# Three passes over the queries instead of two, with the first gathered tile chosen by itself

**Profiler page.** One profiled execution on the slowest core, in us unless ns is written; L12 is line 12 of the kernel. 1 busy time (PEld: TensorE's weight loads), 2 busy tenths in 40 slices (PEclk: granted clock), 3 DMA queues, 4 the chain that ended last, 5 costly groups with the idle time before them and its releaser, 6 DMA issues. The chain is left out here.

```text
span 3240.9 us, 45890 instructions
## 1 busy us (share of the span) xinstructions
PE 3062.9 (95%) x16376; PEld 2044.6 (63%) x16376; DVE 2435.2 (75%) x5411; ACT 1342.0 (41%) x3420; POOL 1335.7 (41%) x1040
## 2 busy tenths in 40 slices
PE   7999899899999999999899988997899999999998
PEld 3466478766666666666344555786666666666664
DVE  6884459889899887877721265498898999788777
ACT  3232112686665655500211153125776655555200
POOL 0000000557675776766200000004666767766653
PEclk9999999999999999999999989998999999999999
DMA  9510252889999999999812011527999999999999
GB/s 313 182 53 27 97 208 74 318 319 404 409 409 396 407 409 408 409 409 409 337 59 84 28 44 39 182 79 259 326 383 409 409 392 407 409 408 409 409 409 354
DMA packets 282970, 931.22 MB, mean 287 GB/s; under 512 B 31836, under 2 KB 32492, under 8 KB 282232
## 3 DMA queue, kind: packets, MB, share of 16 engines
q0 software_dynamic: 147840, 536.96, 42.2%
q1 hardware_dynamic: 134904, 391.34, 31.9%
HBM read 921.87 MB, written 6.32 MB: 286 GB/s over the span
## 5 line engine op out<-in xcount | busy, mean ns | idle before, releaser
L773 PE MATMUL psum<-hT,mod 128*128 128x256 f32 x4096 | 960.7, 389 | 11.1 <-ACT big L1269 9.3
L773 PEld LDWEIGHTS psum<-hT,mod 128*128 128x128 f32 x4096 | 776.2, 194 | 131.5 <-issue 31.1
L1279 ACT ACTIVATE levels<-key_numbers,hT 128x128 bf16<-128x128 f32 x1792 | 567.2, 389 | 176.1 <-PE psum L826 139.6
L1995 DVE SCALAR_TENSOR_TENSOR tmp<-w,small,tmp 128x1024 f32<-128x1024 f32 x339 | 435.6, 1285 | 91.4 <-DMA w<-in_peer_up,tmp 40.1
L2186 POOL DMA_INDIRECT w<-in_peer_u,tmp x172 | 240.4, 1398 | 559.8 <-DVEq L1781 447.4
L1975 DVE CUSTOM_DVE_ANT_0 w<-w,hn 128x1024 f32<-128x1024 f32 x342 | 409.5, 1224 | 73.0 <-DMA w<-in_peer_down,tmp 37.2
L2186 POOL DMA_INDIRECT big<-in_peer_down,tmp x86 | 121.8, 1417 | 688.9 <-DVEq L1781 630.4
L826 PEld LDWEIGHTS psum<-x,levels 128*128 128x128 bf16 x6144 | 228.9, 103 | 178.4 <-issue 136.1
L783 PE MATMUL psum<-rows,big 128*128 128x512 f32 x752 | 337.1, 592 | 0.0
L826 PE MATMUL psum<-x,levels 128*128 128x32 bf16 x6144 | 240.3, 196 | 62.4 <-issue 31.5
L1282 ACT ACTIVATE levels<-levels 128x512 bf16<-128x512 bf16 x448 | 282.3, 630 | 14.2
(11 more groups left out here) (342 smaller groups left out, 4230.3 us busy)
## 6 DMA issues: line engine op xcount, KB each, us to landing
mod<-in_uT SPq DMA_DIRECT2D x256, 512.0 KB
rows<-in_peer_v SPq DMA_DIRECT2D x64, 512.0 KB
rows<-in_peer_up SPq DMA_DIRECT2D x64, 512.0 KB
w<-in_w_in SPq DMA_DIRECT2D x14, 2048.0 KB, 8.0
srow<-in_peer_v SPq DMA_DIRECT2D x32, 512.0 KB
tmp<-in_peer_v SPq DMA_DIRECT2D x32, 512.0 KB
srow<-in_peer_up SPq DMA_DIRECT2D x32, 512.0 KB
tmp<-in_peer_up SPq DMA_DIRECT2D x32, 512.0 KB
```

What stands on the lines that cost most here:

```text
L773: last = nc.tensor.matmul(ps[4 + e % 2][:, 0:ND], ub[e % UV][:, k, :], hT[:, k, ND:SEQ], start=k == 0, stop=k == KC - 1)
L1279: last = nc.scalar.activation(hits[n % HITS][:, j * P:(j + 1) * P], keyno, ACT.Abs, bias=nibT[:, n * BATCH + j:n * BATCH + j + 1])
L1995: last = stt(y, row, c8[g % 2][:, b:b + 1], y, ALU.mult, ALU.add)
```

**Starting point.**

| | before |
|---|---|
| time, median of 3 runs | 3217.06 us (3212.76 to 3218.69) |
| span of the profiled execution | 3240.9 us |
| PE busy | 3062.9 us (95%) |
| PE weight loads busy | 2044.6 us (63%) |
| DVE busy | 2435.2 us (75%) |
| ACT busy | 1342.0 us (41%) |
| POOL busy | 1335.7 us (41%) |
| DMA | 931.22 MB, mean 287 GB/s |
| rate in most slices of the two expert stages | 407 to 410 GB/s |

**Computes.**

```python
qry = (ht @ w_query).reshape(T, PEER_HEADS, 2, PEER_HALF_2)           # 8 heads
sub_scores = jnp.einsum('thpc,hpkc->thpk', qry, sub_keys)
top_s, top_i = lax.top_k(sub_scores, K)                               # K = 16 of 128 keys
cand_s = top_s[:, :, 0, :, None] + top_s[:, :, 1, None, :]
cand_id = top_i[:, :, 0, :, None] * N_KEYS + top_i[:, :, 1, None, :]
best_s, best_c = lax.top_k(cand_s.reshape(T, PEER_HEADS, K * K), K)
expert_id = jnp.take_along_axis(cand_id.reshape(T, PEER_HEADS, K * K), best_c, axis=-1)
gate = jax.nn.softmax(best_s, axis=-1)
...
u = expert_down[ib]                                                   # 128 experts a token, of 16384
a = jnp.einsum('pd,ped->pe', xb, u)
act = jax.nn.gelu(a, approximate=False) * gb
v = expert_up[ib]
return jnp.einsum('pe,ped->pd', act, v)
```

**Patch.** The queries are made in three passes: tiles 2 and 3 together (256 columns of tokens), then tile 0 alone, then tile 1 alone (128 columns each), 48 products with 16 to a pass, where there were 32. Each pass reads the query matrix again, 12 sections of 2 MB a layer instead of 8. A fourth weight buffer lies where x lay, once x is stored aside; from the fourth section of the queries on, the two buffers outside the rows' rings alternate. Tile 0's choice and numbers come before the dense gates are finished, and VectorE runs the first two units ahead of the spreads of the keys, which wait for the end of all queries.

```diff
+PASSES = ((2, 2), (0, 1), (1, 1))
+CHOICE = 16 * len(PASSES)
+EARLY_UNITS = 2
...
         wsec.append(big[:, 48 * 256:64 * 256].rearrange("p (k n) -> p k n", k=KC))
+        wsec.append(x.rearrange("p t d -> p (t d)").rearrange("p (k n) -> p k n", k=KC))
...
-        wide_onehot = part(x_, 8, 4, BF16)
+        wide_onehot = part(lev_, 0, 4, BF16)
...
-        ia = [part(top_, 0, 0.5), part(big, 46, 0.5)]
-        ib = [part(top_, 0.5, 0.5), part(big, 46.5, 0.5)]
+        ia = [part(tmp, 8.5, 0.5), part(top_, 0, 0.5), part(top_, 0, 0.5), part(big, 46, 0.5)]
+        ib = [part(tmp, 9, 0.5), part(top_, 0.5, 0.5), part(top_, 0.5, 0.5), part(big, 46.5, 0.5)]
...
-        order += cols(a["w_out"], 2) + 2 * cols(a["peer_w_q"], 4)
-        order += cols(a["w_in_2"], 7) + cols(a["w_out_2"], 2) + 2 * cols(a["peer_w_query_2"], 4)
-        OUT_FIRST = (7, 24)
-        slot_of = [(n + (n > 16)) % 2 for n in range(len(order))]
-        for first in (9, 26):
-            slot_of[first:first + 8] = [(2, 1 - slot_of[first - 1], slot_of[first - 1])[n % 3] for n in range(8)]
+        order += cols(a["w_out"], 2) + len(PASSES) * cols(a["peer_w_q"], 4)
+        order += cols(a["w_in_2"], 7) + cols(a["w_out_2"], 2) + len(PASSES) * cols(a["peer_w_query_2"], 4)
+        OUT_FIRST = (7, 28)
+        slot_of = [(n + (n > 20)) % 2 for n in range(len(order))]
+        for first in (9, 30):
+            slot_of[first:first + 12] = [2, 1 - slot_of[first - 1], slot_of[first - 1]] + [2 + n % 2 for n in range(9)]
...
+            def late_sections(layer, first):
+
+                set_x_aside(layer)
+                load_section(first)
+                sp.wait_ge(x_stored, 16 * NT * (layer + 1))
+                load_section(first + 1)
+                for e in range(UV):
+                    first_block(layer, e)
+                    second_block(layer, e)
+                for n in range(first + 2, first + 9):
+                    load_section(n)
...
-            set_x_aside(0)
-            for e in range(UV):
-                first_block(0, e)
-                second_block(0, e)
-            for n in range(12, 17):
-                load_section(n)
+            late_sections(0, 12)
...
-                        pe.wait_ge(sc_used, 32 * layer + m - 3)
-                    for t in range(2):
+                        pe.wait_ge(sc_used, CHOICE * layer + m - 3)
+                    for t in range(PASSES[m // 16][1]):
                         last = nc.tensor.matmul(ps[4 + m % 4][:, t * P:(t + 1) * P], qst[m % 2][:, t * P:(t + 1) * P],
                                                 keysT[:, m % 16, :], start=True, stop=True)
                     last.then_inc(sc_done, 1)
...
-                for half, tokens in enumerate((slice(2 * P, 4 * P), slice(0, 2 * P))):
+                for n, (tile, tiles) in enumerate(PASSES):
+                    tokens = slice(tile * P, (tile + tiles) * P)
                     for s in range(4):
                         w = section()
                         for c in range(4):
-                            m = 16 * half + 4 * s + c
+                            m = 16 * n + 4 * s + c
                             bank = next_bank()
                             for k in range(KC):
-                                last = nc.tensor.matmul(bank[:, 0:2 * P], w[:, k, c * P:(c + 1) * P], hT[:, k, tokens],
+                                last = nc.tensor.matmul(bank[:, 0:tiles * P], w[:, k, c * P:(c + 1) * P], hT[:, k, tokens],
                                                         start=k == 0, stop=k == KC - 1)
                             last.then_inc(pj_done, 1)
                             if m:
                                 scores_of(m - 1, 1)
-                scores_of(31, 0)
+                scores_of(CHOICE - 1, 0)
...
-                pe.wait_ge(sc_used, 32 * (layer + 1))
+                pe.wait_ge(sc_used, CHOICE * (layer + 1))
...
-                        if m <= 16:
+                        tile, tiles = PASSES[(m - 1) // 16]
+                        if tiles == 2:
                             last = nc.scalar.activation(late_scores[:, :, c], bank[:, 0:2 * P].rearrange("p (t n) -> p t n", t=2), ACT.Copy)
                         else:
-                            nc.scalar.activation(scores[0][:, c], bank[:, 0:P], ACT.Copy)
-                            last = nc.scalar.activation(scores[1][:, c], bank[:, P:2 * P], ACT.Copy)
+                            last = nc.scalar.activation(scores[tile][:, c], bank[:, 0:P], ACT.Copy)
                         last.then_inc(sc_used, 1)
...
                 gate_exp(DENSE[0])
                 gate_exp(DENSE[1])
-                act.wait_ge(x_stored, 16 * NT * (layer + 1))
+                gate_exp(0)
                 for e in range(3):
                     block_gelu(layer, e)
                 for n in range(len(DENSE)):
                     copy_picks(layer, n)
-                block_gelu(layer, 3)
-                gate_exp(0)
-                for e in range(4, 8):
+                for e in range(3, 8):
...
             def peer(layer):
-                skip(32)
+                skip(CHOICE)
                 step(nc.vector.tensor_copy(place_no, iota.unsqueeze(2).to_broadcast([P, TOPK, 32])))
                 step(nc.vector.tensor_copy(keyno16, keyno))
                 for p in range(4):
-                    dve.wait_ge(sc_used, 32 * layer + 4 * (p + 1))
+                    dve.wait_ge(sc_used, CHOICE * layer + 4 * (p + 1))
                     for t in DENSE:
                         at_once(head_experts(t, p))
-                dve.wait_ge(x_stored, 16 * NT * (layer + 1))
                 for t in DENSE:
                     start_gates(t)
                     at_once(numbers(t, 0, NH))
-                for p in range(3):
-                    dve.wait_ge(sc_used, 32 * layer + 16 + 4 * (p + 1))
+                for p in range(4):
+                    dve.wait_ge(sc_used, CHOICE * layer + 16 + 4 * (p + 1))
                     at_once(head_experts(0, p))
+                start_gates(0)
+                at_once(numbers(0, 0, NH))
+                expert_rows(0)
                 for t in DENSE:
                     finish_gates(t)
-                dve.wait_ge(sc_used, 32 * (layer + 1))
-                at_once(head_experts(0, 3))
-                start_gates(0)
-                dve.wait_ge(picks_turned, len(DENSE) * (layer + 1))
-                at_once(numbers(0, 0, NH))
-                expert_rows(0)
                 finish_gates(0)
+                for u in range(EARLY_UNITS):
+                    run_unit(layer, u)
+                dve.wait_ge(sc_used, CHOICE * (layer + 1))
                 for g in range(WIDE // BATCH):
                     spreads(nc.vector.tensor_copy(key_rows[:, g], spread(keyno[:, 0:QA], [P, QA, BATCH])), 3)
                 spreads(nc.vector.tensor_copy(key_grid, spread(keyno16, [P, P, BATCH])), 4)
...
-                    for u in range(first_units(n - 1), first_units(n)):
+                    for u in range(max(EARLY_UNITS, first_units(n - 1)), first_units(n)):
                         run_unit(layer, u)
```

More of the change, by code:

```diff
@@ L385, in build @@
         row_in = sem("rows_landed")
-        w_landed = [sem(f"w_landed{s}") for s in range(3)]
+        w_landed = [sem(f"w_landed{s}") for s in range(4)]
         dec_in = [sem(f"decay_landed{s}") for s in range(2)]
@@ L602, in _ @@
             sp.dma_start(mod[:, 5, :], a["norm1_gain_2"].partition_broadcast(P)).then_inc(first_in, 16)
-            load_section(17)
+            load_section(21)
             sp.wait_ge(v_free, len(GATHERED) * SLOTS)
-            load_section(18)
+            load_section(22)
             sp.wait_ge(blk_summed, NKEY)
@@ L615, in _ @@
             sp.dma_start(rows[:, 2, :], mod_dram[0, 5 * D:].partition_broadcast(P)).then_inc(gate_in, 16)
-            for n in range(19, 24):
+            for n in range(23, 28):
                 load_section(n)
@@ L623, in _ @@
                 sp.dma_start(dec[h % 2], a["c_decay"][h]).then_inc(dec_in[h % 2], 16)
-            load_section(24)
-            load_section(25)
+            load_section(28)
+            load_section(29)
             sp.wait_ge(pv_used, 8 + 16)
-            load_section(26)
+            load_section(30)
             sp.dma_start(keysT, layer_keys[1].rearrange("d (m n) -> d m n", m=16)).then_inc(keys_in, 16)
[L629 to L636, removed]
+            load_section(31)
+            load_section(32)
+            late_sections(1, 33)
             expert_blocks(1)
@@ L803, in turn_picks @@
                 pe.wait_ge(picks_ready, len(DENSE) * layer + n + 1)
-                for r, v in enumerate((ia[n], ib[n], gate[:, DENSE[n] * SLOTS:(DENSE[n] + 1) * SLOTS])):
+                for r, v in enumerate((ia[DENSE[n]], ib[DENSE[n]], gate[:, DENSE[n] * SLOTS:(DENSE[n] + 1) * SLOTS])):
                     last = nc.tensor.transpose(ps[6 + n][:, r * P:(r + 1) * P], v, ident)
@@ L1234, in queries @@
             def queries(layer):
```

(21 more changed lines are left out.)

**After the run.** Slower: a run takes 0.75% more time than it did.

The changed kernel takes 3244.57 us (median of 4 runs, 3241.31 to 3249.84) against 3217.88 us of the kernel before (4 runs). The ratio is 1.0075, 95% interval 1.0063 to 1.0088: slower by three quarters of a per cent, where slightly faster was forecast. (The two medians alone divide to 1.0083, inside that interval.)

What follows compares the result with a forecast made beforehand. Expert stages were taken as transfer-bound at 409 GB/s, their openings set by VectorE and TensorE. Net 3 us a layer, 6 us in all, plus perhaps 1 or 2 us from shorter TensorE pauses, gave 3209 us, range 3186 to 3238.

Steps and rivals of the forecast that it cites:

- slightly faster was forecast: Whole kernel: 3209 us predicted; chances faster 0.44, within 0.2% 0.27, slower 0.29.
- The step that failed: VectorE before the key spreads: two units hold it about 7 us later, 10 us of work done; net 3 us a layer.
- the credit: Opening of each layer: 10 us of unit work done ahead of the key spreads, set against spreads about 7 us later.
- Queries 20 us longer a layer: TensorE's query products: about 156 us a layer instead of about 135, so first expert products start some 20 us later.
- Rows 9 us sooner: Start of the row gathers: list ready about 152 us after the queries start, against 161 before, so rows 9 us sooner.
- The estimate of when the list is ready: VectorE's choice: 17 us to first scores, dense choice, numbers and four times 7.4 us give about 152 us.
- Almost no overlap with the queries: Row gathers against query products: rows start only about 4 us before the queries end, as VectorE was already slower.
- The way to slower: TensorE, 20 us late, ends eight first products 10 us after gate products could begin before; slack fails; about 3237 us.

Runs made afterwards that it cites:

- the first trace of the kernel before: Kernel before, unchanged, in the earlier of its two traces: span 3240.9 us, against 3220.1 us traced again beside the experiments, where it was timed at 3222.29 us (1.0003).

**Why the prediction was wrong.**

**Main cause.** The new order of VectorE's choice and the two units ahead of the key spreads delay the first gate products of each layer by 18.7 and 15.4 us (from 159.2 to 177.9 us, and from 161.4 to 176.8 us, after the start of the queries). 5 and 3 us of that come back in the stretch behind it; 12.5 and 13.7 us reach the end of the layer, 26 of the 28 us by which the traces differ. With order and units alone, on two passes, the kernel was just as slow (3245.88 us, ratio 1.0075, 1.0047 to 1.0104); with the three passes alone it took 3228.48 us (1.0028, 1.0016 to 1.0039).

**There are two causes, and either is enough.** The gate products need two things. One is the dense picks, the chosen numbers and gates of the dense tiles: TensorE turns (transposes) them between its third and fourth expert product, and they come from VectorE. The other is VectorE's key spreads. The change delays both. Added to the three passes by itself, finishing the dense gates late cost 26 us (3254.34 us, ratio 1.0108), and so did the early units (29 us, 3257.28 us, ratio 1.0109). They are two waits side by side, so they do not add: the changed kernel has both and is at 1.0075. Taking its units out brought nothing back (3252.63 us, 1.0099, 1.0073 to 1.0126; the traces span 3248.2 and 3248.0 us), since the late picks went on holding TensorE.

**The step that failed: two units hold VectorE until about 7 us later, with 10 us of unit work done by then, so net 3 us a layer are won.** Both halves were off. The spreads began 18.7 and 14.8 us later. The larger part of that miss is the zero it was counted from. By the prediction's own numbers the spreads were to begin about 170 us after the queries' start (an estimate: 2213.3, where they begin in the first trace of the kernel before, less the 2050 it counted from, is 163; plus 7), and they began at 171.9 and 170.5. But in the kernel before they began at 153.2 and 155.7, not at 163. The 9 us by which the rows were to come sooner, which would have paid for the units, were not there (1.1 and 2.6 us). The smaller part is the rows: in layer 0 eight of them took 16.5 us and not 10, as VectorE used each row when it landed, with the transfers just started, while before those rows landed during the spreads. The other half is the credit: 9.8 us of unit work done ahead shortened the stretch from the first gate to the first second product by only about 4 us, from 98 to 101 us down to 95 to 97 (one trace of each of seven kernels; the first trace of the kernel before, with 107 and 111 us, fits neither). Work pulled ahead was counted at full value, and the empty time around it not at all.

**What the prediction left out.** Nowhere did it count that the dense gates are now finished behind tile 0's row list. The turning of the dense picks stands between TensorE's third and fourth expert product, and in every trace the fourth product starts only behind it. In the changed kernel TensorE waits there 8.3 us, with five products still to do ahead of the gates. They took 19.42 us instead of 17.43, as the wait also cost clock: the granted clock between 579 and 585 us was 0.50, the 1.2 GHz level, after TensorE had worked 3.00 us of the 11 before; it was 1.00 while the kernel before made these five products. The Trainium skill, page "TensorE: Matmul & The Clock Gate", Part 1, gives these two levels of TensorE's clock, 1.2 GHz when idle and 2.4 GHz when busy. The trace agrees: apart from the two windows of 2 us in which it changes, the granted clock from 568 to 600 us reads 1.00 or 0.50.

```profile
568.00:579.00 11.00, 3.00 (x14) 2.29 (x13) 10.24 (x18) 0.38 (x1) 0.73 (x1) 0.82 0.32 95
579.00:585.00 6.00, 5.36 (x15) 4.23 (x16) 3.50 (x10) 1.23 (x6) 4.48 (x6) 0.50 0.77 249
```

(Windows of the changed kernel: busy us of PE, PEld, DVE, ACT, POOL, granted PE clock, DMA share, GB/s.)

**Queries 20 us longer a layer: too much.** They took 6.8 and 6.0 us longer. The 20 us of the forecast came from dividing the busy time of a group by its records, which gave 0.153 us for 128 columns and 0.226 us for 256. The last record of a group runs on under the next group, so this makes short groups look dear. From start to start it is 0.111 us and 0.216 us, and the sum of the prediction (512 wide and 128 narrow records before, 256 and 640 after) comes to 124.8 and 126.3 us: 1.5 us longer and not 20. Halving the columns nearly halves the cost. In layer 0 most of the rest of the 6.8 us is 2.0 us of waits for weight sections and some 2 us of clock: the first 5 us of the queries had a granted clock of 0.55, against 1.00 in the kernel before. The third pass, with all that it brings, cost 7 to 9 us in the whole kernel when it was made alone.

**Rows 9 us sooner: too much.** The first gather came 1.1 and 2.6 us sooner. The estimate of when the list is ready, 152 us after the queries' start, was right for the changed kernel (151.1 and 152.1); the 161 us for the kernel before was not (152.2 and 154.7), as it rested on a start of the queries some 7 us too early (2211 less 161 is 2050, and in that trace they start at 2056.7).

**Almost no overlap with the queries: right, and more so.** The first gather is issued 18 us after the queries end (151.1 against 132.7 us). VectorE, not the scores, sets when the list is there: once it has begun its choice, VectorE waits 1.4 us in all for scores of the changed kernel in layer 0. A third pass cannot hasten the list by much.

**The way to slower.** The prediction gave 3237 us for gate products 10 us late that are not caught up, for the reason that TensorE is 20 us late with its queries. Late gate products are what happened, by more: 15 to 19 us late, and most of it kept. Longer queries were the smaller part.

**What to carry to other kernels.**

Before moving work ahead of something, ask what waits for that something on the other engines. Here the finish of the dense gates came some 15 us later on VectorE and two units went ahead of the spreads, and the gate products need both what was put off and what was pushed back. Look above all for a queue that meets the late result in its middle: what is behind it waits too, needed or not. And count work pulled forward at what the later stretch gets shorter by, and with the time that its data takes to land: here 9.8 us of it took 16.5 us and gave back about 4.

Two ways of reading a profile also cost this forecast its numbers. Take the cost of a matrix product from start to start, and not from the busy time of a short group. And take both sides of a comparison from the same zero in the same trace: the 9 us that were to be won lay in a start read 7 us too early.

**What was not expected of the hardware.**

A float32 product with 128 columns costs 0.111 us a record, from start to start, against 0.216 us with 256: 52%, nearly the half. That holds in groups of 16 records (1.78 us) and in the groups of four between wide products (0.44 us), so a narrow product between wide ones costs no more. The figures 0.123, 0.153 and 0.173 us (63.0 / 512, 39.1 / 256, and 44.4 / 256 in the changed kernel), which busy time divided by count gives for the same product, differ only by how short the groups are: each group adds some 0.17 us of its last record, which the next group covers.
